# A hybrid trunk layer on one core: the branch stage and the merge stage in one block, with the first chunk taken through separate tiles

## What was changed

The barrier and the separate block of the merge go; each engine's merge code stands right behind its head loop. The branch tiles are laid out in another order, so that a reload of chunk 0 of `ya_d` (`Y0`) can go over tiles that the last head no longer needs. GpSimd splits it into `Y0H` and `Y0L`. The first four merge products (row blocks 0 to 3 of chunk 0) read these tiles. ScalarE and VectorE then copy them into `YO`, where the later row blocks read chunk 0. The first four row blocks are made chunk by chunk, the others as before row by row. The loads of `ob_d` are issued after `AM` block 1 and the fourth merge product, instead of right behind the first `AM` block, and the gate loads follow the new order. The work of the rest is unchanged.

```diff
+        def order(p, s):
+            if (p, s) == (0, 0):
+                return [(m, n) for n in range(NCH) for m in range(4)]
+            return [(m, n) for m in range(4) for n in range(NCH)]
+
+        def y0_load(sp):
+            sp.wait_ge(ya_out[0], NH * 32)
+            sp.wait_ge(ya_out[1], NH * 16)
+            sp.wait_ge(scanned, NH * 6)
+            sp.dma_start(Y0[:], ya_d.rearrange("(k p) t -> p k t", p=P)[:, :, 0:CH]).then_inc(y0_in, 16)
...
+        def merge_sync(sp):
+                sp.wait_ge(product, NH * NS)
+                for n in range(1, NCH):
+                    cols = slice(n * CH, (n + 1) * CH)
+                    sp.dma_start(YO_FULL[:, 1, :, cols],
+                                 ya_d.rearrange("(k p) t -> p k t", p=P)[:, :, cols]).then_inc(ch_in[n], 16)
+                sp.wait_ge(product, NH * NS)
+                mod_weights(sp, 0)
+                sp.wait_ge(bi_zero, 1)
...
+                for b in range(1, 4):
+                    sp.wait_ge(am_mm, b)
+                    mod_weights(sp, b)
+                    if b == 1:
+                        sp.wait_ge(y0_kept, 2)
+                        sp.wait_ge(m_product, 4)
+                        for n in range(NCH):
+                            cols = slice(n * CH, (n + 1) * CH)
+                            sp.dma_start(OBL_FULL[:, :, cols],
+                                         ob_d.rearrange("(k p) t -> p k t", p=P)[:, :, cols]) \
+                              .then_inc(ch_in[NCH + n], 16)
+                for b in range(4, NB):
+                    if b < 8:
+                        sp.wait_ge(m_product, b + 5)
...
+                    wload(sp, b % 4, w_oa_v if b < KT else w_ob_v, (b % KT) * P)
...
+        def merge_gpsimd(pool):
+                pool.wait_ge(y0_in, 16)
+                nc.gpsimd.tensor_copy(Y0H[:], Y0[:]).then_inc(y0_hi, 1)
+                pool.wait_ge(y0_hi, 1)
+                nc.gpsimd.tensor_tensor(Y0L[:], Y0[:], Y0H[:].bitcast(F32), ALU.subtract).then_inc(y0_lo, 1)
+                pool.wait_ge(head_stored, NH + 1)
...
+        def merge_tensor(pe):
...
+                        for j, (m, n) in enumerate(order(p, s)):
+                            step = s * 4 * NCH + (p * KT * NCH + j)
+                            early = (p, s, n) == (0, 0, 0)
+                            if n == 0:
+                                pe.wait_ge(w_lo, s * 4 + (W_SPLIT + p * KT + m + 1))
+                            if (p, s, m) == (0, 1, 0) and n == 0:
+                                pe.wait_ge(y0_kept, 2)
+                            if early:
+                                pe.wait_ge(y0_hi, 1)
...
+                                    rhs = (Y0H, Y0L)[b][:, k, :] if early else src[:, k, n * CH:(n + 1) * CH]
...
+                            ins.then_inc(m_product, 1)
+                            if j % NCH == 0:
+                                mod_rows(p * KT + 4 * s + j // NCH)
...
                     for t, js in enumerate(fills()):
+                        if last and t == 6:
+                            y0_load(sp)
                         after(js[0])
...
                 head(NH - 1, True)
+                merge_sync(sp)
...
-        next_stage()
...
-        with nc.Block() as block:
-            @block.sync
-            def _(sp):
-                for p, (dst, src) in enumerate(((YO_FULL[:, 1], ya_d), (OBL_FULL[:], ob_d))):
-                    for n in range(NCH):
-                        cols = slice(n * CH, (n + 1) * CH)
-                        sp.dma_start(dst[:, :, cols],
-                                     src.rearrange("(k p) t -> p k t", p=P)[:, :, cols]) \
-                          .then_inc(ch_in[p * NCH + n], 16)
-                    if p == 0:
-                        mod_weights(sp, 0)
...
-                for b in range(4, NB):
-                    sp.wait_ge(am_mm, b - 3)
-                    mod_weights(sp, b - 3)
-                    sp.wait_ge(m_product, (b - 3) * NCH)
-                    wload(sp, b % 4, w_oa_v if b < KT else w_ob_v, (b % KT) * P)
```

More of the change, by code:

```diff
@@ L454, in trunk @@
         XW = P + 1
+        CU = br("CU", [P, 2, CH])
+        CC = br("CC", [P, 2, CH])
+        CY = br("CY", [P, 2, CH])
+        KH = br("KH", [P, 2, 2, 2, P])
+        KHT = br("KHT", [P, 2, 4, P])
+        ZS = br("ZS", [P, 2, CH])
+        VT = br("VT", [P, 2, CH])
+        RM = br("RM", [P, 3 * XW])
+        after_y0 = br.at
         QT = br("QT", [P, T])
@@ L461, in trunk @@
         SC = br("SC", [P, 2, P])
-        RM = br("RM", [P, 3 * XW])
-        ZS = br("ZS", [P, 2, CH])
         QR = br("QR", [P, 2, CH])
-        VT = br("VT", [P, 2, CH])
-        KH = br("KH", [P, 2, 2, 2, P])
-        KHT = br("KHT", [P, 2, 4, P])
         G = br("G", [P, 2, 2, 5, 2 * P])
@@ L472, in trunk @@
         OB = br("OB", [P, 2, P])
-        CU = br("CU", [P, 2, CH])
-        CC = br("CC", [P, 2, CH])
-        CY = br("CY", [P, 2, CH])
         CWP = br("CWP", [P, NCOL])
@@ L638, in level_diffs @@
             ins.then_inc(made, 1)
+        MIX = nc.alloc_sbuf_tensor_at("MIX", [P, KT, T], F32, offset=hi - KT * T * 4)
+        YO = nc.alloc_sbuf_tensor_at("YO", [P, 2, KT, T], F32R, offset=HT_OFF)
+        mg = Region(nc, after_h, hi - KT * T * 4)
+        YO_FULL = nc.alloc_sbuf_tensor_at("YO_FULL", [P, 2, KT, T], F32, offset=HT_OFF)
+        OBL_FULL = nc.alloc_sbuf_tensor_at("OBL_FULL", [P, KT, T], F32, offset=mg.at)
+        OBL = mg("OBL", [P, KT, T], F32R)
+        Y0 = nc.alloc_sbuf_tensor_at("Y0", [P, KT, CH], F32, offset=after_h)
@@ new lines, in trunk, with mod_weights @@
+        Y0L = nc.alloc_sbuf_tensor_at("Y0L", [P, KT, CH], F32R, offset=after_h)
+        Y0H = nc.alloc_sbuf_tensor_at("Y0H", [P, KT, CH], F32R, offset=after_h + KT * CH * 4)
+        assert after_y0 >= after_h + 2 * KT * CH * 4
+        GL = mg("GL", [P, 4, CH])
+        MP = mg("MP", [P, 2, CH])
+        BI = mg("BI", [P, 16, 64])
+        NI = mg("NI", [P, 4, 64])
+        AM = nc.alloc_sbuf_tensor_at("AM", [P, KT, GW], F32, offset=W_OFF + 4 * SLOT)
+        NB = 2 * KT
+        def mod_weights(eng, b):
+            eng.dma_start(AM[:], w_ada_v[:, :, 2 * D + b * GW:2 * D + (b + 1) * GW]).then_inc(am_in, 16)
@@ new lines, in trunk @@
+        ch_in = [sem(f"ch_in{i}") for i in range(2 * NCH)]
+        ch_hi = sem("ch_hi")
+        ch_lo = sem("ch_lo")
+        sg_in = [sem(f"sg_in{i}") for i in range(4)]
+        sg_used = sem("sg_used")
+        m_product = sem("m_product")
+        m_part = sem("m_part")
+        m_a = sem("m_a")
+        m_sum = sem("m_sum")
+        am_in = sem("am_in")
+        am_mm = sem("am_mm")
+        am_row = sem("am_row")
+        am_fix = sem("am_fix")
+        bi_in = sem("bi_in")
+        bi_zero = sem("bi_zero")
@@ new lines, in trunk @@
+        mod_out = sem("mod_out")
+        g2_out = sem("g2_out")
+        y0_in = sem("y0_in")
+        y0_hi = sem("y0_hi")
+        y0_lo = sem("y0_lo")
+        y0_kept = sem("y0_kept")
+        def order(p, s):
[7 more added lines that the diff above has]
+            sp.dma_start(Y0[:], ya_d.rearrange("(k p) t -> p k t", p=P)[:, :, 0:CH]).then_inc(y0_in, 16)
@@ new lines, in merge_sync @@
+        def merge_sync(sp):
[7 more added lines that the diff above has]
+                sp.wait_ge(bi_zero, 1)
+                for j in range(4):
+                    sp.dma_start(BI[32 * j:32 * j + 2],
+                                 b_ada[0, 2 * D:6 * D].rearrange("(b j i) -> j b i", j=4, i=64)[j]
+                                 .partition_broadcast(2)).then_inc(bi_in, 16)
+                    sp.dma_start(NI[32 * j:32 * j + 2],
+                                 norm2[0].rearrange("(b j i) -> j b i", j=4, i=64)[j]
+                                 .partition_broadcast(2)).then_inc(bi_in, 16)
+                for b in range(1, 4):
[12 more added lines that the diff above has]
+                        sp.wait_ge(m_product, b + 5)
+                        if b == 5:
+                            sp.wait_ge(am_mm, 4)
+                            mod_weights(sp, 4)
+                    else:
+                        sp.wait_ge(am_mm, b - 3)
+                        mod_weights(sp, b - 3)
+                        sp.wait_ge(m_product, (b - 3) * NCH)
+                    wload(sp, b % 4, w_oa_v if b < KT else w_ob_v, (b % KT) * P)
+                    if b == KT + 3:
+                        for slot in range(4):
+                            sp.dma_start(WED[:, slot], w_o_v[:, :, slot * GW:(slot + 1) * GW]).then_inc(wo_in, 16)
+                for b in range(NB - 3, NB):
+                    sp.wait_ge(am_mm, b)
+                    mod_weights(sp, b)
@@ new lines, in merge_gpsimd @@
+        def merge_gpsimd(pool):
[4 more added lines that the diff above has]
+                pool.wait_ge(head_stored, NH + 1)
+                for j, (m, n) in enumerate(order(0, 0)):
+                    pool.wait_ge(sg_used, j + 1)
```

(262 more changed lines are left out.)

## The program it belongs to

```python
h = rmsnorm(x, norm1) * (1.0 + sc1) + sh1
x_in, bg, cg, q, zf, zb, iv, og, ga, gb = split_proj(jnp.dot(h, w_in))
ya = jnp.dot(bg * short_conv(cg * x_in, conv_w, conv_b, row_w), w_out_a)
ob, S = hgrn2_branch(q, zf, zb, iv, og, lb, onorm, s0)       # 8 heads
yb = jnp.dot(ob.astype(x.dtype), w_out_b)
mix = jnp.dot(jax.nn.sigmoid(ga) * ya + jax.nn.sigmoid(gb) * yb, w_o)
mod = (jnp.dot(jax.nn.silu(cond), w_ada) + b_ada)            # six 1024-wide vectors
x = x + g1 * mix                                             # then the routed experts
```

## Where the time went without the edit

| what | value |
|---|---|
| time, median of 3 (lowest to highest) | 2462.17 us (2460.3 to 2464.15) |
| the profiled execution: own time / span | 2457.89 us / 2456.0 us |
| granted TensorE clock, mean of the span | 0.974 |
| PE busy / DVE / ACT / POOL | 94% / 58% / 46% / 19% |
| branch products, L731 | 5,760 matmuls, 1048.6 us busy |
| merge products, L1465 | 960 recorded matmuls, 177.2 us busy |
| POOL subtraction of 128x1024, L1709 | 2384 ns each |

### Profiler output for the unedited kernel

How to read it: one execution, slowest core, us unless ns; L and a number is a source line. 1 busy time by engine, 2 the same in 40 slices (tenths; PEclk the granted TensorE clock), 3 DMA queues, 4 the chain that set the end, 5 groups by cost and what they waited for, 6 DMA issues and landing times. The chain is left out here.

```text
span 2456.0 us, 45543 instructions
## 1 busy us (share of the span) xinstructions
PE 2320.6 (94%) x17782; PEld 2052.2 (84%) x17782; DVE 1425.1 (58%) x2780; ACT 1137.3 (46%) x1847; POOL 464.4 (19%) x602
## 2 busy tenths in 40 slices
PE   5899999999999999999969998938999999999996
PEld 4899999999999999999969997836777777777773
DVE  4564545536355563645532434577787787787685
ACT  5635445444444544445420203215655655665663
POOL 0110111112111110202101103321232221223221
PEclk8999999999999999999989999968999999999998
DMA  7112121121212112021274634434888888888875
GB/s 263 37 48 66 32 81 44 54 59 42 74 37 73 43 58 64 29 84 37 66 271 158 222 114 150 174 122 164 295 304 308 296 300 312 296 296 296 301 287 187
DMA packets 230361, 377.29 MB, mean 154 GB/s; under 512 B 12215, under 2 KB 162055, under 8 KB 230190
## 3 DMA queue, kind: packets, MB, share of 16 engines
q1 hardware_dynamic: 214948, 328.14, 37.3%
q0 software_dynamic: 15072, 46.54, 6.8%
q10 hardware_dynamic: 170, 0.05, 0.0%
HBM read 330.75 MB, written 44.07 MB: 153 GB/s over the span
## 5 line engine op out<-in xcount | busy, mean ns | idle before, releaser
L731 PE MATMUL bank<-HT,W 128*128 128x384 f32 x5760 | 1048.6, 338 | 11.9 <-ACT HT L310 7.6
L731 PEld LDWEIGHTS bank<-HT,W 128*128 128x128 f32 x5760 | 995.5, 188 | 15.9 <-issue 8.1
L2403 DVE TENSOR_TENSOR WL<-WF,WH 128x2048 fp32r<-128x2048 f32 x192 | 433.4, 2284 | 157.0 <-ACT WH L2308 156.9
L2308 ACT ACTIVATE WH<-WF 128x2048 fp32r<-128x2048 f32 x192 | 358.5, 1917 | 207.2 <-DMA WF<-in_w_e_down_dram 126.6
L1465 PE MATMUL bank<-YO,W 128*128 128x384 f32 x960 | 177.2, 341 | 16.4 <-ACT YO L1483 16.4
L1465 PEld LDWEIGHTS bank<-YO,W 128*128 128x128 f32 x960 | 169.7, 192 | 18.5 <-issue 16.7
L2172 POOL DMA_INDIRECT x_d<-YS,IDX x15 | 84.1, 5608 | 505.2 <-DVE YS L2441 505.2
L2248 PE MATMUL bank<-WH,XH 128*128 128x512 f32 x512 | 167.5, 409 | 1.1 <-DVE IDX L2396 1.1
L2248 PE MATMUL bank<-WH,XL 128*128 128x512 f32 x512 | 159.2, 392 | 0.0
L2254 PE MATMUL bank<-WL,XH 128*128 128x512 f32 x512 | 137.8, 391 | 0.0
L1306 POOL TENSOR_TENSOR KH<-X 128x256 f32<-128x256 f32 x32 | 26.4, 835 | 551.3 <-DVE X L1074 380.7
(11 more groups left out here) (299 smaller groups left out, 3429.2 us busy)
## 6 DMA issues: line engine op xcount, KB each, us to landing
WF<-in_w_e_gate_dram SPq DMA_DIRECT2D x64, 1024.0 KB, 8.1
WF<-in_w_e_up_dram SPq DMA_DIRECT2D x64, 1024.0 KB, 8.0
WF<-in_w_e_down_dram SPq DMA_DIRECT2D x64, 1024.0 KB, 9.8
W_FULL<-in_w_in_dram SPq DMA_DIRECT2D x80, 512.0 KB, 3.7
AM<-in_w_ada_dram SPq DMA_DIRECT2D x16, 1024.0 KB, 5.5
sg_d<-QR SPq DMA_DIRECT2D x48, 192.0 KB, 1.9
GL<-sg_d POOLq DMA_DIRECT2D x48, 192.0 KB, 3.3
AW<-in_w_ada_dram SPq DMA_DIRECT2D x4, 2048.0 KB, 17.1
```

The costliest lines, as they stand in the source:

```text
L731: ins = nc.tensor.matmul(bank[:, 0:CH], W[:, slot, a, k, :], HT[:, b, k, at * CH:(at + 1) * CH], start=(i == 0 and k == 0), stop=(i == 2 a ...
L2308: nc.scalar.activation(WH[:, q % NR_], WF[:, q % 8], ACT.Copy).then_inc(h_made, 1)
L2403: nc.vector.tensor_tensor(WL[:, q % NR_], WF[:, q % 8], WH[:, q % NR_].bitcast(F32), ALU.subtract).then_inc(l_made, 1)
```

## Expected

TensorE was taken to bound both stages. The terms 6.0 - 2.2 + 1.7 - 3.3 summed to 2.2 us won, giving a forecast of 2460 us, range 2455 to 2465.

## On the chip

About level: a run takes 0.17% more time than it did.

| | kernel before | changed kernel |
|---|---|---|
| time, median of 19 runs each (lowest to highest) | 2460.0 us (2457.4 to 2464.2) | 2464.75 us (2461.3 to 2468.3) |
| ratio of the times | | 1.0017, 95% interval 1.0010 to 1.0024 |
| profiled execution, span | 2456.0 us | 2463.5 us |
| TensorE's waits for the modulation weights `AM` | 4.5 us in 3 waits | 23.1 us in 3 waits |

The kernel became slower by 0.17%, some 4.2 us by the ratio (the two medians of the table lie 4.75 us apart); the interval leaves out zero. The larger number of runs puts the kernel before at 2460.0 us. The 7.5 us between the two spans are more than the ratio says.

The account below looks back on a forecast made before the run.

Parts of the forecast that it names:

- first weight block reached sooner: Behind merge product 0: the first modulation weights land near 1248.7 instead of 1254.67 us, 6.0 us won, not 16.4.
- half clock behind that wait: After TensorE's idle time of about 14 us: clock at 0.50, the next product 6.59 instead of 4.3 us, 2.2 us lost.
- wait for the second block goes: At the second block of modulation weights: TensorE's wait of 1.73 us disappears, 1.7 us won.
- new wait for the third block: Third weight block, queued behind 4.7 MB of recurrence chunks: needs about 17 us, TensorE arrives after about 14; 3.3 us lost.
- The one chunk less: On the queue ahead of the first weight block: one 1.57 MB chunk fewer, 4.0 us at 390 GB/s.
- `ob_d` chunks that no longer compete: Loads ahead of the first weight block: the recurrence's chunks no longer compete with them, some 0.8 us won.
- its way to the slower side: Third block's wait drops the clock again and the four weight slots come late: some 5 us lost on top, 2465 us.
- late weight slots: First merge group: chunk-wise order frees all four weight slots only at its end; part of some 5 us lost on top.
- the cast: GpSimd's split of the first chunk: some 7 us for each of two operations, with about 20 us available.

## Review

### Why the prediction was right in its mechanism and wrong in its sign

The forecast was 2460 us against a time before of 2462.2, that is, 2.2 us faster and most likely within 0.2%; measured were 4.2 us slower (ratio 1.0017, 1.0010 to 1.0024), so within 0.2%, but on the other side. That 2464.75 us lies inside the stated 2455 to 2465 us is in part luck: the forecast was counted from 2462.2 us, the median of three runs, and over 19 runs the kernel before takes 2460.0 us.

The main cause of the measured outcome: TensorE's wait moved instead of vanishing. The first merge product starts at once now, but right behind it stands a modulation product whose weights still come behind two 1.57 MB chunks on the same queue. TensorE stood still 15.5 us for them, where it had stood still 16.4 us for the first chunk. Besides, the late issue of the three chunks of `ob_d` put 4.7 MB ahead of the third weight block: a new wait of 6.6 us and 2.6 us of work at the half clock behind it. With the `ob_d` chunks spread behind the weight blocks alone the kernel took 2457.2 us instead of 2464.75, with the first weight block ahead of the chunks alone 2455.4 us, and with both 2446.0 us, 0.57% below the kernel before (interval 0.44% to 0.71%).

Step by step, from the two traces (a positive sign is time lost; the branch stage is what stood ahead of the merge, its last work on TensorE a transpose):

| term | forecast | measured |
|---|---|---|
| first weight block reached sooner | -6.0 | -5.1: 24.8 us after the branch stage's last transpose before, 19.7 after |
| half clock behind that wait | +2.2 | +2.0: modulation product 1.89 instead of 1.07 us, next product 5.4 instead of 4.2 |
| wait for the second block goes | -1.7 | -3.3: 1.73 us, and 72 matmuls behind it 12.76 instead of 14.33 us |
| new wait for the third block | +3.3 | +9.2: 6.63 us, the modulation product +0.8, 72 matmuls 14.56 instead of 12.76 us |
| end of the branch stage | 0 | +0.7 |
| start of the next stage | 0 | +0.7 |
| sum | -2.2 | +4.2 |

The sum can be checked in one piece: from the last weight load issue of the branch stage to the first product of the next stage the kernel before takes 265.7 us (1216.69 to 1482.41) and the changed one 269.9 (1217.30 to 1487.22), 4.2 us more. Behind it the changed kernel's profiled execution is another 2.7 us longer (976.3 against 973.6 us). The profiled execution of the kernel before was itself 2.1 us faster than its median, so this is not counted to the change; two single traces can't rule a small share out.

- That only a small part of the 16.4 us would be won, because the wait for the first weight block stands right behind the first product: right, and shown by issuing that block first (the wait was 5.4 us instead of 15.5). Of the 6.0 us forecast 5.1 came. SyncE issued its first chunk of the merge 4.0 us after the end of the branch stage instead of 5.3: 1.3 us, as forecast (1.2). The one chunk less brought the other 3.8 us (19.5 us from the first chunk's issue to the block's use before, 15.7 after), as forecast for it (4.0); a further 0.8 us for `ob_d` chunks that no longer compete doesn't show.
- That the clock falls in the new idle time and the cost now lies in the open: right, 2.0 us against 2.2. The split was not: all of it was expected on the product behind the wait, and 0.8 us fell on the modulation product and 1.2 on that product.
- The step that failed: "the third block now queues behind 4.7 MB of recurrence chunks issued at the fourth product: 5.8 MB and the gate tiles need about 17 us from there ... 3.3 us lost". The mechanism was right and its size was not: the wait alone was 6.6 us. The block was usable 20.2 us after the first chunk's issue (1266.72 to 1286.96 us), TensorE was there after 13.6. The 17 us were right as bytes over rate: 6.7 MB moved, at 387 to 404 GB/s from 1269 to 1285 us. What they left out is the start and the end. In the two windows of 1 us from 1267 to 1269 us the traffic was only 31 and 140 GB/s, so it was full 2.3 us after the issue; from 1285 us on it was 32 GB/s and less, and TensorE started on the block 2.0 us later. The profile before already had a duration for a like sequence, with both ends in it: three chunks and one weight block on the same queue had taken 19.5 us from the first issue (1235.19) to use (1254.67). Read from there, the wait would have been 5.9 us.
- And the wait was long enough for the clock to fall, which cost 2.6 us more. The forecast had that only as its way to the slower side, some 5 us on top and 2465 us in all. That this stands next to the measured 2464.75 us is luck: it was counted from 2462.2 us, and it rested on late weight slots too, which didn't come (no wait for the split weights shows in this stage).
- The wait of 1.7 us for the second block before had also been followed by a stretch at the half clock (14.33 us for 72 matmuls, the clock 0.50 from 1272 to 1274 us), and in the changed kernel both are gone: 3.3 us. This was readable in the same trace and was left out.
- Two terms were missing. GpSimd's subtraction held VectorE up for 5.6 us beside the last head (6.83 instead of 1.2 us), and the branch stage ended 0.7 us later; with that subtraction held back until the last head was done that stretch took 12.99 us, against 13.70 in the changed kernel and 12.95 in the kernel before. (The other half of the split, the cast, took 2.75 us where 7 were forecast, at no consequence.) And the last merge product and the first product of the next stage lie 7.56 us apart instead of 6.86, in the changed kernel and in all of its variants with another order of loads. Between them is the one barrier that is left. What makes the 0.7 us wasn't tried and stays open; that the semaphores of both stages are now cleared there is only a guess.

So the removal of the barrier moved SyncE's first load ahead by 1.3 us only: the program still makes SyncE wait for the last stores of the branch stage. The last one was issued at 1233.26 us, the chunk at 1235.25.

### What to carry to other kernels

When a wait is to be removed, look at what stands next in the waiting engine's program: if its data come through the same queue, the wait may only change its name. The load that is needed first must be issued first; here that alone turned a loss of 0.17% into a gain of 0.18%, and spreading a large prefetch between small urgent loads added as much again. Price a queued load by a trace row of a like load from its issue to its use; bytes over the rate of a full DMA left out some 3 us here. And look in the trace for slow work behind each wait of a few microseconds: here it was up to 2.6 us.

### What the runs showed of the hardware

- A wait of TensorE can cost more than its length. After 5.4, 6.6 and 15.5 us of idle time the modulation product took 1.89 us instead of 1.07, and behind it a product, or the first matmuls of a row, ran at the half clock and took another 1.0 to 1.8 us more. Short waits went both ways in the kernel before: behind 1.76 us of idle time the modulation product took 1.07 us and the 72 matmuls after it 12.75 us, at a clock of 1.00, so nothing was lost; behind 1.73 us the modulation product took 1.08 us, but the 72 matmuls after it 14.33 us, with the clock at 0.50 from 1272 to 1274 us.
- A VectorE operation with two SBUF inputs stood still while GpSimd's subtraction ran: it ended 1.08 us behind GpSimd's end in both places (1224.35 and 1225.43 us; 1238.94 and 1240.02 us), close to its own duration of 1.23 us. The Trainium skill, "SBUF — State Buffer", section "SBUF: two separate sides", says that the port pair of the two engines is an exclusive lock held for a whole instruction, and that a VectorE operation with two SBUF inputs needs it against a GpSimd operation that reads SBUF; both traces agree, with 6.83 and 5.33 us for an operation of 1.23.
- The same 1 MB load took 14.6 us from issue to use behind two 1.57 MB chunks and 5.5 us ahead of them; the median of all 16 such loads of the changed kernel is 5.4 us to landing, so ahead of the chunks it took as long as a typical one. The Trainium skill, "DMA: Bandwidth & Descriptors", section "Queues, rings and completion order", says that each DMA engine consumes descriptors in ring order; the two times agree with it.
